# Chunk recurrence of a hybrid attention, RWKV-7 and PEER layer: the power turned by transposes, output and state gain in one product, the last chunk's work spread between the levels

## The diff under test

- `l`, the power in its other orientation, is no longer squared by products of its own: at every level TensorE transposes the block-diagonal `nt_d` (`turn_power`), and ScalarE copies the result into `l_d`. The product that made the first `l` from the chunk goes as well, and with it the mask `tri_l`, `l_s` and `rk_s`, `rb_s` as tiles of their own.
- The output and the increment of the state share their weights (`out_and_gain`): `v_d` and `u_d` are each loaded once and multiply 128 columns, [rk | k] and [rb | b]. The increment comes out in the other orientation, is kept as `gain_d`, and is transposed before it is added to the state.
- The advance of chunk t-1 is cut into pieces that lie between the levels of chunk t. The products of chunk t+1 with its keys and rates (`by_keys`, `by_rates`) and their masks stand at the end of step t.
- The last level has its own position in the count: 6 levels for 5 and one more.

In the diff below most removed lines are left out, since they stand in the listing above.

```diff
-    LEVELS = 5
+    LEVELS = 6
...
-        l_s, z_s, u_s, s_s = (stacked(n) for n in ("l_s", "z_s", "u_s", "s_s"))
+        z_s, s_s = (stacked(n) for n in ("z_s", "s_s"))
         xn_s = sb("xn_s", [P, G, 2, CH])
         x_s, nt_s = xn_s[:, :, 0, :], xn_s[:, :, 1, :]
-        nt_d, l_d, x_d, u_d, s_d = (diagonal(n) for n in ("nt_d", "l_d", "x_d", "u_d", "s_d"))
-        rb_s, rk_s, v_s, r_s = ([stacked(f"{n}{b}") for b in range(2)] for n in ("rb_s", "rk_s", "v_s", "r_s"))
+        nt_d, l_d, x_d, u_d, s_d, gain_d = (diagonal(n) for n in ("nt_d", "l_d", "x_d", "u_d", "s_d", "gain_d"))
+        v_s, r_s = ([stacked(f"{n}{b}") for b in range(2)] for n in ("v_s", "r_s"))
         mt_d = [diagonal(f"mt_d{b}") for b in range(2)]
-        v_d, b_d = ([in_slot(flat, f + b) for b in range(2)] for f in (0, 2))
...
+        v_d = [in_slot(flat, b) for b in range(2)]
+        a_d = [in_slot(feat, 14 + b) for b in range(2)]
+        rb_b = [in_slot(flat, 2 + b).rearrange("p g (x c) -> p g x c", x=2) for b in range(2)]
+        rk_k = [in_slot(feat, 12 + b).rearrange("p g (x c) -> p g x c", x=2) for b in range(2)]
...
+            def by_keys(t, b):
                 pe.wait_ge(loaded[b], seen(by_two(t, b)))
...
+                atleast(pe, natural, 2 * t)
+                each_pair(2, P, lambda g: dia[b][:, g, 2, :], lambda g: stk[b][:, g, 0:2, :]).then_inc(keys_made, 1)
+            def by_rates(t, b, advances):
+                atleast(pe, v_ready, t)
+                if advances:
+                    atleast(pe, s_added, t - 1)
+                each_pair(5, P, lambda g: dia[b][:, g, 1, :], lambda g: stk[b][:, g, 0:2, :]).then_inc(power_made, 1)
+            def turn_power(t, k):
+                pe.wait_ge(nt_dia, seen(LEVELS * t + k + 1))
+                atleast(pe, l_dia, LEVELS * t + k)
                 for g in range(G):
...
+                    n = 4 if g < G // 2 else 7
+                    at = n * HALF + g % (G // 2) * P
+                    last = pe.transpose(ps[:, at:at + P], nt_d[:, g, :], ident[:])
+                last.then_inc(l_turned, 1)
+            def raise_by(t, k):
+                pe.wait_ge(l_dia, seen(LEVELS * t + k + 1))
+                if k:
+                    pe.wait_ge(xadded, seen((LEVELS - 1) * t + k))
+                else:
+                    atleast(pe, x_ready, t)
+                if k < LEVELS - 1:
+                    pe.wait_ge(nt_stk, seen((LEVELS - 1) * t + k + 1))
+                lo, hi = 1 if k == 0 else 0, 1 if k == LEVELS - 1 else 2
+                for g in range(G):
+                    last = pe.matmul(ps[:, g * P + lo * CH:g * P + hi * CH], l_d[:, g, :], xn_s[:, g, lo:hi, :],
                                      start=True, stop=True)
...
+                last.then_inc(raised, 1)
+            def sums(n, groups, *terms):
+                for g in groups:
                     for i, (lhs, rhs) in enumerate(terms):
                         last = pe.matmul(ps[:, n * HALF + g * CH:n * HALF + (g + 1) * CH], lhs[:, g, :],
                                          rhs[:, g, :], start=(i == 0), stop=(i == len(terms) - 1))
                 return last
+            def out_and_gain(o, groups):
+                for g in groups:
+                    both = ps[:, 5 * HALF + g * P:5 * HALF + (g + 1) * P]
+                    pe.matmul(both, v_d[o][:, g, :], rk_k[o][:, g, :, :], start=True, stop=False)
+                    pe.matmul(both[:, 0:CH], s_d[:, g, :], r_s[o][:, g, :], start=False, stop=False)
+                    last = pe.matmul(both, u_d[:, g, :], rb_b[o][:, g, :, :], start=False, stop=True)
+                return last
             def step(t, b, prepares, advances):
                 p, o = t - 1, 1 - b
+                after = follows(t, prepares)
                 if prepares:
...
+                    turn_power(t, 0)
+                    pe.wait_ge(rb_masked, seen(t + 1))
+                    turn(5, lambda g: dia[b][:, g, 3, :]).then_inc(v_turned, 1)
+                    raise_by(t, 0)
+                if advances:
+                    pe.wait_ge(v_ready, seen(p + 1))
+                    pe.wait_ge(masked, seen(t + 1 if prepares else t))
+                    pe.wait_ge(kept, seen(2 * t))
+                    if not prepares:
+                        pe.wait_ge(natural, seen(2 * t))
+                    atleast(pe, updated, p)
+                    sums(2, range(0, G // 2), (mt_d[o], v_s[o]), (a_d[o], s_s))
+                if prepares:
+                    turn_power(t, 1)
+                if advances:
+                    sums(2, range(G // 2, G), (mt_d[o], v_s[o]), (a_d[o], s_s)).then_inc(z_made, 1)
+                if prepares:
+                    raise_by(t, 1)
+                if advances:
+                    pe.wait_ge(x_ready, seen(p + 1))
+                    pe.wait_ge(z_copied, seen(p + 1))
+                    sums(3, range(G), (x_d, z_s)).then_inc(u_made, 1)
+                if prepares:
+                    turn_power(t, 2)
                 if advances:
                     pe.wait_ge(natural, seen(2 * t))
...
+                    if prepares:
+                        pe.wait_ge(v_ready, seen(t + 1))
                     atleast(pe, state, p)
...
+                    pe.wait_ge(u_dia, seen(p + 1))
+                    out_and_gain(o, range(0, 3))
                 if prepares:
...
+                    raise_by(t, 2)
                 if advances:
...
+                    out_and_gain(o, range(3, 6))
                 if prepares:
...
+                    turn_power(t, 3)
                 if advances:
...
+                    out_and_gain(o, range(6, G)).then_inc(y_made, 1)
                 if prepares:
...
+                    raise_by(t, 3)
+                    pe.wait_ge(masked, seen(t + 1))
+                    if advances:
+                        pe.wait_ge(u_dia, seen(p + 1))
+                    turn(2, lambda g: dia[b][:, g, 1, :]).then_inc(turned, 1)
+                    turn_power(t, 4)
+                    pe.wait_ge(natural, seen(2 * t + 1))
+                    turn(2, lambda g: dia[b][:, g, 2, :]).then_inc(turned, 1)
+                    raise_by(t, 4)
+                    if advances:
+                        pe.wait_ge(gain_dia, seen(p + 1))
+                        turn(5, lambda g: gain_d[:, g, :]).then_inc(gain_turned, 1)
+                    if after:
+                        by_keys(t + 1, o)
+                    turn_power(t, 5)
+                    if after:
+                        by_rates(t + 1, o, advances)
+                    raise_by(t, 5)
+            by_keys(0, 0)
+            by_rates(0, 0, False)
             steps(pe, step)
...
+            def mask_keys(t, b):
+                dve.wait_ge(keys_made, seen(t + 1))
                 for s, rows in enumerate(halves):
                     dve.tensor_tensor(by_dir(blocks(mt_d[b], s)), part(2, 1)[rows], tri_of(rows, 1), ALU.mult)
...
+                dve.tensor_tensor(by_dir(rk_k[b][:, :, 0, :]), part(2, 0), tri_of(every, 0), ALU.mult
+                                  ).then_inc(masked, 1)
+            def mask_power(t, b):
+                dve.wait_ge(power_made, seen(t + 1))
+                atleast(dve, l_turned, LEVELS * t)
+                for s, rows in enumerate(halves):
+                    last = dve.tensor_tensor(by_dir(blocks(nt_d, s)), part(5, 1)[rows], tri_of(rows, 1), ALU.mult)
+                last.then_inc(nt_dia, 1)
+                dve.tensor_tensor(by_dir(nt_s), part(5, 1), tri_of(every, 1), ALU.mult).then_inc(nt_stk, 1)
+                dve.tensor_tensor(by_dir(rb_b[b][:, :, 0, :]), part(5, 0), tri_of(every, 0), ALU.mult
+                                  ).then_inc(rb_masked, 1)
+            def outs(x):
+                return bank(5, 2).rearrange("p (g x c) -> p g x c", x=2, c=CH)[:, :, x, :]
+            def of_raised(x):
+                return pairs(bank(0, 2)).rearrange("p (g x) c -> p g x c", x=2)[:, :, x, :]
+            def keep_power(t, k):
+                dve.wait_ge(raised, seen(LEVELS * t + k + 1))
                 for s in range(2):
...
+                    last = dve.tensor_copy(blocks(nt_d, s), of_raised(1)[halves[s]])
+                last.then_inc(nt_dia, 1)
+            def add_raised(t, k):
+                dve.wait_ge(xadded, seen((LEVELS - 1) * t + k))
+                dve.tensor_tensor(x_s, x_s, of_raised(0), ALU.add).then_inc(xadded, 1)
+            def keep_stacked():
+                dve.tensor_copy(nt_s, of_raised(1)).then_inc(nt_stk, 1)
             def step(t, b, prepares, advances):
...
+                p, o = t - 1, 1 - b
+                after = follows(t, prepares)
                 if prepares:
...
+                    dve.wait_ge(nt_stk, seen((LEVELS - 1) * t + 1))
+                    atleast(dve, x_ready, t)
+                    dve.tensor_tensor(x_s, nt_s, eye[:].unsqueeze(1).broadcast_to([P, G, CH]), ALU.add
+                                      ).then_inc(xadded, 1)
+                    keep_power(t, 0)
```

(166 more changed lines are left out.)

25 lines of the change are left out of this document (removed).

## The program it belongs to

```python
def wkv7_step(state, inp):
    r, w, k, v, kk, a = inp
    sa = jnp.einsum('bhvk,bhk->bhv', state, -kk)
    state = (state * w[:, :, None, :]
             + sa[..., :, None] * (kk * a)[:, :, None, :]
             + v[..., :, None] * k[:, :, None, :])
    y = jnp.einsum('bhvk,bhk->bhv', state, r)
    return state, y
...
    y = (wkv7_scan(rh, heads(decay[:, :, 0]), heads(k_dir[:, :, 0]), vh, kk, heads(a[:, :, 0]), False)
         + wkv7_scan(rh, heads(decay[:, :, 1]), heads(k_dir[:, :, 1]), vh, kk, heads(a[:, :, 1]), True))
```

## Where the time went without the edit

| | |
|---|---|
| time, median of 3 runs | 4376.7 us (4372.96 to 4377.62) |
| profiled execution | 4375.28 us, span 4373.5 us |
| TensorE (PE) busy | 3535.8 us, 81% of the span |
| VectorE (DVE) busy | 2540.5 us, 58% |
| ScalarE (ACT) busy | 1281.5 us, 29% |
| mean granted clock of TensorE | 0.938 |

### Its profile

How to read it: one execution, slowest core, us unless ns; L and a number is a source line. 1 busy time by engine, 2 the same in 40 slices (tenths; PEclk the granted TensorE clock), 3 DMA queues, 4 the chain that set the end, 5 groups by cost and what they waited for, 6 DMA issues and landing times.

```text
span 4373.5 us, 49486 instructions
## 1 busy us (share of the span) xinstructions
PE 3535.8 (81%) x13404; PEld 2045.5 (47%) x13404; DVE 2540.5 (58%) x5442; ACT 1281.5 (29%) x3619; POOL 1415.1 (32%) x1238
## 2 busy tenths in 40 slices
PE   8986644999999898887887887887887887887776
PEld 3434413999999744443333333333333333333322
DVE  2215483444444258866666676676666666667444
ACT  0003461233223222322333333333333333333222
POOL 0000001000000002454554554554554554554553
PEclk9987766999999799999999999999999999999999
DMA  2110043111111146998998999998999999999997
GB/s 78 38 44 10 16 150 101 35 43 41 34 35 32 53 169 250 417 421 356 421 421 367 422 421 370 422 421 366 421 422 376 415 421 390 403 421 408 407 421 328
DMA packets 266999, 1179.55 MB, mean 270 GB/s; under 512 B 88896, under 2 KB 126400, under 8 KB 134080
## 3 DMA queue, kind: packets, MB, share of 16 engines
q0 software_dynamic: 147456, 1073.81, 59.4%
q1 hardware_dynamic: 119488, 105.08, 7.4%
HBM read 1147.87 MB, written 30.93 MB: 270 GB/s over the span
## 4 chain that ended last, share of the span: by engine, by line
DVE 20%; DMA 17%; PE 14%; issue 10%; ACT 2%; POOL 2%; DVEq 1%; ACTq 0%; POOLq 0%; SPq 0%
DMA mixT<-in_uv,ex_picks 12%; PE ps L1372 8%; DVE ex_more L1626 5%; DMA ex_more<-in_uv,ex_picks 5%; DVE mixT L1626 3%; PE ps L1326 3%; PE ps L1306 2%; POOL mixT L1235 1%; DVE ex_hot L1604 1%; DVE ex_hot L1601 1%; DVE ex_row L1606 1%; DVE ex_sc L1564 1%; DVE ex_i L1570 1%; DMA ex_ahead<-hidden 1%; DVE ex_at L1570 1%
## 5 line engine op out<-in xcount | busy, mean ns | idle before, releaser
L1372 PE MATMUL ps<-mixT,ex_diag 128*128 128x512 f32 x2048 | 943.6, 604 | 220.3 <-ACT ex_diag L1468 220.3
L1372 PE MATMUL ps<-ex_more,ex_diag 128*128 128x512 f32 x2048 | 938.0, 601 | 210.6 <-ACT ex_diag L1468 210.5
L1235 POOL DMA_INDIRECT mixT<-in_uv,ex_picks x512 | 674.5, 1317 | 752.5 <-PE ps L1372 658.6
L1626 DVE CUSTOM_DVE_ANT_0 mixT<-mixT,ex_hc 128x1024 f32<-128x1024 f32 x512 | 617.2, 1224 | 399.5 <-DMA mixT<-in_uv,ex_picks 373.7
L1626 DVE CUSTOM_DVE_ANT_0 ex_more<-ex_more,ex_hc 128x1024 f32<-128x1024 f32 x512 | 616.8, 1225 | 332.6 <-DMA ex_more<-in_uv,ex_picks 310.7
L1235 POOL DMA_INDIRECT ex_more<-in_uv,ex_picks x512 | 620.1, 1211 | 554.6 <-PE ps L1372 432.5
L1372 PEld LDWEIGHTS ps<-mixT,ex_diag 128*128 128x128 f32 x2048 | 376.4, 191 | 727.7 <-issue 373.9
L1372 PEld LDWEIGHTS ps<-ex_more,ex_diag 128*128 128x128 f32 x2048 | 369.3, 190 | 695.9 <-issue 369.2
L1460 ACT ACTIVATE ex_act_z<-ex_z 128x2 f32<-128x2 f32 x512 | 104.1, 203 | 1416.3 <-DVE ex_z L1626 1416.1
L1468 ACT ACTIVATE ex_diag<-ident,ex_wt 128x128 f32<-128x128 f32 x1024 | 346.9, 386 | 0.0
L169 PE MATMUL ps<-xT,pr_w 128*128 128x512 f32 x640 | 277.1, 596 | 18.0 <-DMA pr_w<-in_w_tiles 18.0
(11 more groups left out here) (282 smaller groups left out, 3767.5 us busy)
## 6 DMA issues: line engine op xcount, KB each, us to landing
chunks<-pc_st SPq DMA_DIRECT2D x16, 1280.0 KB, 6.5
rc_dia<-chunks SPq DMA_DIRECT2D x256, 64.0 KB, 2.5
rc_stk<-chunks SPq DMA_DIRECT2D x32, 384.0 KB, 3.7
pr_w<-in_w_tiles SPq DMA_DIRECT2D x20, 512.0 KB, 3.3
feat<-in_wq SPq DMA_DIRECT2D x8, 1024.0 KB, 11.9
mixT<-in_uv,ex_picks POOLq DMA_INDIRECT x512, 11.7
ex_more<-in_uv,ex_picks POOLq DMA_INDIRECT x512, 12.1
xT<-in_x_t SPq DMA_DIRECT2D x2, 2048.0 KB, 9.5
```

What stands on the lines that cost most here:

```text
L1235: pool.indirect_dma_start(out=slot[j], out_offset=None, in_=uv, in_offset=bass.IndirectOffsetOnAxis(ap=picks[b][:, j:j + 1], axis=0),).the ...
L1372: last = pe.matmul(ps[:, m * HALF:(m + 1) * HALF], diag[:, j, :], slot[j][:, D + m * HALF:D + (m + 1) * HALF], start=False, stop=False)
L1626: dve.tensor_tensor_reduce(slot[j][:, 0:D], slot[j][:, 0:D], hc[:], 1.0, 0.0, ALU.mult, ALU.add, z[:, j:j + 1]).then_inc(dotted, 1)
```

## A guess before measuring

It took TensorE to bound each recurrence step: 7.9 us less work, part returned as waits (about 4.5 us against 3) and clock (1 to 1.5), net about 5.5 us, 16 times: 88 us. Forecast 4288 us, range 4252 to 4332.

## Timing with the edit

Faster: a run takes 3.7% less time than it did.

The changed kernel takes 4211.0 us (median of 4, 4209.1 to 4215.0) against 4376.2 us before: ratio 0.9626, 95% interval 0.9614 to 0.9638.

A forecast was written before the change was run, and what follows sets the result against it.

The forecast's parts named there:

- Its structure: Chunk recurrence: sixteen steps in series, each bounded by TensorE; what a step saves comes off the end.
- the clock: TensorE in a recurrence step: more idle time puts it at 1.2 GHz more often, costing 1 to 1.5 us.
- the waits: TensorE's idle time between operations of a recurrence step: about 4.5 us after the change against 3 before.
- Removed work: TensorE's products and transposes in a recurrence step: 42.4 us before and 34.5 after, 7.9 less.
- The two prices: TensorE time per round in a recurrence step: 1.8 us for eight products, 0.93 for eight transposes.
- four entries: Gaps left: about 0.5 us each before u product, level 4, x_ready; 1.5 to 2 us at the step's turn.
- the turn of the step: End of a recurrence step, where VectorE masks keys before the power: 1.5 to 2 us of TensorE idle.

## Review

### Why the change gained nearly twice what was predicted

The prediction gave 88 us, the change 165. Its structure held: TensorE bounds a step of the recurrence, the removed work shortens the step, and what the step saves comes off the end. Two terms were wrong, the clock and the waits, both about what happens between the levels (a level squares the power once; a round is the 8 products or 8 transposes of one operation).

**Removed work: nearly right.** The prediction counted 42.4 us of TensorE work a step before and 34.5 after, 7.9 less. Without gaps and at full clock the old work takes 42.35 us a step (measured in the old kernel with the output's products spread between the levels, where TensorE is busy all the time); the changed kernel's TensorE is busy 35.00 us, in all but the last of the 15 steps at full clock. That is 7.35 less. The two prices behind the prediction, 1.8 us for a round of products and 0.93 for one of transposes, stood in none of the rows that it named; the full-load run gives 16 and 8 times 0.112 us, 1.80 and 0.90. Taken back alone, each part of the saving shows in the time: output and gain in products of their own again made the kernel 65 us slower (3.4 us a step, TensorE busy 3.4 more), and turning the power by full products instead of transposes 65 us (4.1 us a step, busy 5.1 more, 1.0 of it hidden in waits). The reckoning by rounds worked because a product costs the same with 64 and with 128 columns. The first of these two runs added 32 instructions a step by splitting 128 columns into twice 64, at 0.107 us each (3.41 us); the second added 48 of 128 columns, at 0.106 each (5.08 us). Under full load, 5648 instructions in 635.3 busy us are 0.112 us each, and the loads of weights (PEld) are busy 632.9 of 635.4 us. The Trainium skill, page "TensorE: Matmul & The Clock Gate", section "LDWEIGHTS (loading the stationary operand)", gives the nanoseconds of a weight load as its columns over 1.2; for 128 columns that is an estimate of 107 ns. The 0.112 us of the trace are 5% above it. Each weight is thus worth using for as many columns as there are, which is what the shared product does.

**Clock: the step that failed, with the wrong sign.** The prediction said that more idle time would leave the clock at 1.2 GHz more often, for 1 to 1.5 us a step. The mean granted clock went from 0.95 to 1.00 instead, a gain of 2.45 us a step (44.80 us busy before, 42.35 for the same work at full clock). The granted clock says the same: 0.05 of 47.83 us is 2.4. The prediction priced the sum of the idle time, and expected that sum to rise. In these runs the sum does not order the clocks: 3.0 us a step went with 0.95 in the kernel before, 2.55 with 1.00 in the changed one, and 6.4 with 0.98 when its last chunk's work stood in lumps. What differs is the gaps that the sum is made of. Stretches of 2 us in the kernel before, around its gap of 1.74 us:

```profile
1084.00:1086.00 2.00, 0.54 (x5) 0.54 (x5) 1.96 (x4) 1.40 (x3) 0.00 (x0) 1.00 0.00 0
1086.00:1088.00 2.00, 2.00 (x18) 2.00 (x17) 0.47 (x1) 0.00 (x0) 0.00 (x0) 0.86 0.00 0
1088.00:1090.00 2.00, 2.00 (x11) 2.00 (x11) 0.00 (x0) 0.00 (x0) 0.00 (x0) 0.50 0.00 0
```

PE is busy 0.54 of 2 us, then fully, and soon runs 11 instructions in the time of 20 at a clock of 0.50 (1.2 GHz). The same follows the step's other gap, of 1.26 us (the first line has the gap, the second the clock behind it):

```profile
1101.07 3.67 PE L853 MATMUL ps<-rc_xn_s,rc_l_d 128*128 128x64 f32 x16 [1.26 <-ACT rc_l_d L1027]
1102.00:1104.00 2.00, 2.00 (x11) 2.00 (x10) 0.00 (x0) 0.00 (x0) 0.00 (x0) 0.50 0.00 0
```

Read in stretches of 2 us over the 15 steps, the clock fell 4 times in or shortly behind the gap of 1.74 us and 11 times in or shortly behind that of 1.26 (in the last of the steps the two are 1.89 and 1.31 us long). The changed kernel's idle time of 2.55 us a step is little less than the 3.02 of before, but cut into six waits, the longest 0.61 us, in each of 14 steps, and there the clock stayed at 1.00. Only in its 15th, which has no next chunk's products to put between the levels, does TensorE wait 1.16 us ahead of the last product, shortly behind one of 0.61, and its clock falls:

```profile
1320.00:1324.00 4.00, 2.62 (x22) 2.15 (x21) 3.21 (x5) 0.73 (x2) 0.00 (x0) 1.00 0.00 0
1324.00:1328.00 4.00, 3.60 (x20) 3.60 (x21) 1.37 (x3) 0.34 (x1) 0.00 (x0) 0.64 0.00 0
1328.00:1332.00 4.00, 4.00 (x21) 4.00 (x20) 1.67 (x4) 0.00 (x0) 0.00 (x0) 0.50 0.00 0
```

Two runs show that the gaps and not the load did it. The changed kernel with its last chunk's work in lumps, the same products with gaps of 1.24, 1.49 and 1.24 us, fell to a mean of 0.98: beside 3.9 us of waits it paid 1.4 us a step of busy time, of which about 0.9 is the clock (an estimate from the 0.98). The old kernel with the output spread, the full load without gaps, stood at 1.00 from the second of the 15 steps on. The Trainium skill, page "TensorE: Matmul & The Clock Gate", section "What's actually happening", says that a gate sets the array's clock by how busy the array has been recently, with 1.2 GHz as the state after idling. The granted clock in these rows agrees: it has the two levels, and its falls stand behind idle time. What decides whether a given gap is followed by a fall is open. It is not its length alone: the gap of 1.26 us was followed by more falls than that of 1.74, and in the run with the lumps a lone gap of 1.24 us never was, while the pair of 1.49 and 1.24 us, 1.1 us apart, was in 8 of 15 steps. And in the kernel before the gap of 1.74 us was followed by no fall one step later:

```profile
1134.00:1136.00 2.00, 0.26 (x3) 0.13 (x2) 1.79 (x3) 1.64 (x3) 0.00 (x0) 1.00 0.00 0
1136.00:1138.00 2.00, 2.00 (x19) 2.00 (x20) 0.88 (x2) 0.00 (x0) 0.00 (x0) 1.00 0.00 0
```

**Waits: too high.** The prediction expected idle time to rise from 3 to 4.5 us a step. It fell from 3.02 to 2.55. The sum itself was off: its four entries, 0.5 us each ahead of the product of `u`, at level 4 and for the last sum of `x`, and 1.5 to 2 us at the turn of the step, make 3.0 to 3.5 and not 4.5. In a step read one by one, TensorE waited 0.55 us at the turn for VectorE's masked power and 0.16 for the last mask, 0.71 in all, since the last product of the step covers the masks of the keys. It waited 0.39 us for the last sum of `x`, 0.47 ahead of the output (and not ahead of the product of `u`), and 0.61 and 0.36 at level 4, twice what was expected there.

**The sum.** Per step 7.35 (work) + 2.45 (clock) + 0.47 (waits) = 10.27 us, against 10.28 measured; the prediction had 7.9 - 1.25 - 1.5 = 5.15, which it put at about 5.5. Of the 5.1 us between 10.27 and 5.15, the clock makes 3.7, the waits 2.0, and the work takes 0.55 back. The main cause of the 165 us is in two halves. Spreading the last chunk's products between the levels is the first: it takes 85 us off the old kernel by itself, 5.47 us a step, 3.02 of waits and 2.45 of clock. The removed TensorE work is the second: it brings the spread kernel from 4290.2 to 4211.0 us, 79 us, or 4.8 us a step, 7.35 less 2.55 of waits: with less work TensorE waits again at places in the series of transposes, copies and product. In the other order the halves are the same size: the changed kernel with its last chunk's work in lumps is 82 us faster than the old one, and the spreading takes off 82 more. How much the products for the next chunk at the end of a step give by themselves was not measured.

### What to carry to other kernels

When two chains share TensorE, cut the independent one into pieces of the size of the other's waits before anything is removed from it: here that order alone was worth 2%, with no product saved. Price a gap twice, once for its idle time and once for the products that may run at half clock after it, and list the gaps one by one with their places: the sum of the idle time did not tell the clock here, and neither did the length of a gap alone. Once TensorE is full, count loads of weights and not columns (up to the 128 tried here), and take each weight through all its columns at once; part of the saving comes back as waits.

### What the runs showed of the hardware

- The granted clock of TensorE fell to 1.2 GHz after single gaps of about 1.3 and 1.7 us (1.26 to 1.89), in 15 of 30 cases, in a TensorE that was 94% busy, and cost 2.45 us of a step of 47.8. With no gap above 0.61 us and 93% busy (35.0 of 37.55 us) it stayed at 2.4 GHz for 14 steps.
- Transposes did not bring the clock down: the changed kernel runs 10 rounds of them beside 14 rounds of products in a step, at 1.00. A long run of transposes alone was not tried.
- A round of 8 float32 transposes takes 8 instructions and 0.9 us at TensorE's pace of 0.112 us for each, a round of 8 float32 products 16 instructions and 1.8 us. Six turns as products instead of transposes added 5.08 us, 0.85 each.
